# A PEER decoder layer: two of eight token blocks computed densely, one and a half summed on VectorE

## Chip, cores and metric

One core of one Trainium2 chip. The metric is the device time of one execution in microseconds (us). All data is float32.

## What is computed

For 1,024 tokens of width 1,024: one input projection, an RG-LRU branch, a gated-MLP branch, an output projection and a LayerNorm give x1. Then product-key retrieval (PEER): 16,384 experts, each one row of `peer_u` and one of `peer_v`; per token 8 heads choose 16 experts each.

```python
scores = jnp.einsum('thpd,hpnd->thpn', (xt @ wq).reshape(t, 8, 2, 128), sub_keys)
s1, i1 = lax.top_k(scores[:, :, 0], 16)
s2, i2 = lax.top_k(scores[:, :, 1], 16)
top_s, pos = lax.top_k((s1[..., :, None] + s2[..., None, :]).reshape(t, 8, 256), 16)
idx = take_along_axis(i1 * 128 + i2, pos)
gate = softmax(top_s)
h = einsum('thkd,td->thk', u_tab[idx], x1)
out = layer_norm(ALPHA * x1 + einsum('thk,thkd->td', gelu(h) * gate, v_tab[idx]))
```

## The kernel before

Tokens lie in 8 **blocks** of 128, one token per partition. The first half of the tokens (blocks 0 to 3) goes through all projections ahead of any retrieval. From then on retrieval is the backbone, and the projections of the second half are laid beside it.

A block has 8 heads of 16 experts. A head is two **half-heads** of `RING` = 8 slots, so there are 16 half-heads per block and 128 in all. For one half-head:

- GpSimd issues 8 gathers of `peer_u` rows and 8 of `peer_v` rows into rings `u_area` and `v_rows` (`gather`, L363). One gather brings 128 rows of 4 KB, 512 KB. A u slot may be refilled when its dot product is done (`u_used`), a v slot when its matmuls are done (`v_used`). The order is: u of this half-head, then v of the one before.
- VectorE makes 8 dot products with `x1_now` (`dots`, L1273), ScalarE a GELU (L546), VectorE the weights (L1280) and from each weight a diagonal matrix (`diagonals`, L1286), one half-head behind the dots.
- TensorE multiplies diagonal by v rows, two matmuls of 512 columns per slot, summed in two PSUM banks (L888).

VectorE also chooses the experts of the next head (`select`, L1220 to L1256, and `gate`). All of it is float32, and a float32 matmul shows as two records in the profile.

Each engine has a hand-written order: `phase(s)` puts one step of the second half's projections beside one half-head, on TensorE ahead of that half-head's combining. The steps are `a1` (v projection, beside block 0), `a2_step` (8 channel tiles of four steps, one step per half-head, blocks 1 and 2), `a3` (output projection, block 3) and `a4` (queries and scores of 16 key tiles, with VectorE's `top_keys`, blocks 0, 3 and 4). The first half's `a4` is beside block 0. Blocks 5 to 7 have no projection beside them. At the end of each block ScalarE copies the banks to `res` and VectorE does the last LayerNorm (`finish`).

## Time and profile before

| | us |
|---|---|
| timed runs | 3352.90, 3354.55, 3363.01 |
| median | 3354.55 |
| span of the profiled execution | 3360.6 |
| TensorE busy | 2932.9 (87%) |
| VectorE busy | 2398.5 (71%) |
| GpSimd busy | 2222.9 (66%) |
| ScalarE busy | 588.5 (18%) |
| data moved | 1181.25 MB |
| of it by gathers | 1073.87 MB |

The profiled execution's own time is known as its span, from the first to the last instruction; what lies around the span is not reported apart. "Busy" is the time in which an engine had an instruction in it. The mean granted TensorE clock is 0.933 of full speed.

### The profile page before, as it was taken

To read this page: it belongs to the slowest core of one execution; us is meant where nothing else is said; L and a number is where in the kernel's file an instruction comes from. 1 tells how busy PE (TensorE), PEld (TensorE's weight loads), DVE (VectorE), ACT (ScalarE), POOL (GpSimd) and SP (SyncE) were. 2 spreads that over 40 slices of the span, in tenths; PEclk is the share of its full clock that TensorE was granted. 3 is DMA by queue.
4 is the path that set the end of the run, shared out by engine and by line. 5 is a ranking of instruction groups with operands and counts; after the bars stand their busy time and mean duration, and the time that the engine had idled before them with its cause. 6 is when DMAs were issued, how large, how long until landed. Compare 5 with 4: busy or idle time off the path is not lost.

```text
span 3360.6 us, 34011 instructions
## 1 busy us (share of the span) xinstructions
PE 2932.9 (87%) x7424; PEld 1424.7 (42%) x7424; DVE 2398.5 (71%) x5988; ACT 588.5 (18%) x797; POOL 2222.9 (66%) x2120
## 2 busy tenths in 40 slices
PE   8999799998999999998979899877777777777777
PEld 7887444443444444443434444332333333333233
DVE  5555688867677767776777888867766766776764
ACT  4764101101222221111010111001110111111110
POOL 0000467777777777777677777777777777777775
PEclk9999899999999999999989999988988888888888
DMA  5223699999999999999999999999999999999997
GB/s 193 90 84 124 241 334 391 386 385 351 367 392 390 395 365 380 394 384 394 330 411 393 399 382 400 368 375 389 396 394 381 398 389 380 399 393 383 379 385 296
DMA packets 323022, 1181.25 MB, mean 351 GB/s; under 512 B 35840, under 2 KB 35840, under 8 KB 322944
## 3 DMA queue, kind: packets, MB, share of 16 engines
q0 software_dynamic: 294912, 1073.87, 83.2%
q1 hardware_dynamic: 25872, 98.62, 7.8%
q10 hardware_dynamic: 2160, 7.87, 0.6%
q8 instruction: 31, 0.51, 0.1%
q14 instruction: 47, 0.39, 0.0%
HBM read 1171.82 MB, written 8.39 MB: 351 GB/s over the span
## 4 chain that ended last, share of the span: by engine, by line
PE 62%; DMA 11%; DVE 9%; issue 7%; POOL 6%; DVEq 3%; ACT 1%; POOLq 0%; ACTq 0%; SPq 0%
PE ps L888 37%; PE ps L682 12%; DMA u_area<-peer_u_dram,id_now 11%; PE ps L691 6%; DVE u_area L1273 4%; POOL u_area L363 4%; PE ps L785 3%; DVEq L1279 2%; POOL v_rows L363 2%; PE ps L706 1%; DVE diag L1286 1%; PE ps L751 1%; PE ps L824 0%; PE ps L823 0%; PE ps L866 0%
## 5 line engine op out<-in xcount | busy, mean ns | idle before, releaser
L888 PE MATMUL ps<-v_rows,diag 128*128 128x512 f32 x4096 | 1926.6, 631 | 378.6 <-DVE diag L1286 378.5
L1273 DVE CUSTOM_DVE_ANT_0 u_area<-u_area,x_now 128x1024 f32<-128x1024 f32 x1024 | 1234.5, 1225 | 441.5 <-DMA u_area<-peer_u_dram,id_now 413.6
L888 PEld LDWEIGHTS ps<-v_rows,diag 128*128 128x128 f32 x4096 | 823.4, 203 | 1457.3 <-issue 1064.2
L363 POOL DMA_INDIRECT v_rows<-peer_v_dram,id_now x1024 | 1140.6, 1114 | 387.4 <-issue 275.6
L363 POOL DMA_INDIRECT u_area<-peer_u_dram,id_now x1024 | 1065.0, 1040 | 356.9 <-issue 256.4
L546 ACT ACT_TABLE_LOAD x98 | 125.7, 1283 | 1159.9 <-DVE hdot L1273 1147.3
L682 PE MATMUL ps<-x_area,w_area 128*128 128x512 f32 x640 | 279.9, 592 | 0.0
L1286 DVE TENSOR_SCALAR diag<-ident,wact 128x128 f32<-128x128 f32 x1024 | 220.9, 308 | 36.4 <-PE ps L888 20.3
L376 POOL CAST id_now<-ids 128x16 uint32 (+1 forms) x64 | 15.4, 241 | 349.1 <-DVE ids L1254 348.9
L682 PE MATMUL ps<-v_area,w_area 128*128 128x512 f32 (+1 forms) x512 | 221.4, 585 | 0.0
L682 PEld LDWEIGHTS ps<-x_area,w_area 128*128 128x128 f32 x640 | 121.0, 190 | 149.2 <-issue 149.2
L682 PEld LDWEIGHTS ps<-v_area,w_area 128*128 128x128 f32 x512 | 96.9, 190 | 116.9 <-issue 113.2
L691 PE MATMUL ps<-x_high,w_high 128*128 128x512 f32 x320 | 128.6, 402 | 0.0
L691 PE MATMUL ps<-x_high,w_low 128*128 128x512 f32 x320 | 124.7, 390 | 0.0
L691 PE MATMUL ps<-x_low,w_high 128*128 128x512 f32 x320 | 124.6, 389 | 0.0
L542 ACT ACT_TABLE_LOAD x56 | 71.8, 1283 | 281.8 <-DVE less L1238 281.6
L1082 DVE TENSOR_TENSOR w_low<-w_area,w_high 128x1024 fp32r<-128x1024 f32 x56 | 67.4, 1222 | 67.4 <-ACT w_high L419 67.1
L546 ACT ACTIVATE hact<-hdot 128x8 f32<-128x8 f32 x128 | 26.7, 209 | 501.1 <-DVE hdot L1273 500.0
L1273 DVE DVE_READ_ACCUMULATOR2_ANT hdot<- 128x1 f32 x1024 | 84.0, 82 | 0.0
L419 ACT ACTIVATE w_high<-w_area 128x1024 fp32r<-128x1024 f32 x56 | 58.9, 1053 | 42.2 <-PE ps L751 18.7
L691 PEld LDWEIGHTS ps<-x_low,w_high 128*128 128x128 f32 x320 | 60.1, 188 | 14.0 <-issue 1.9
L691 PEld LDWEIGHTS ps<-x_high,w_high 128*128 128x128 f32 x320 | 60.1, 188 | 13.8 <-issue 1.9
(165 smaller groups left out, 1895.5 us busy)
## 6 DMA issues: line engine op xcount, KB each, us to landing
w_area<-w_mix_dram SPq DMA_DIRECT2D x64, 512.0 KB, 6.6
w_area<-w_q_dram SPq DMA_DIRECT2D x32, 576.0 KB, 7.1
u_area<-peer_u_dram,id_now POOLq DMA_INDIRECT x1024, 6.6
v_rows<-peer_v_dram,id_now POOLq DMA_INDIRECT x1024, 6.5
w_area<-w_gb_dram SPq DMA_DIRECT2D x16, 640.0 KB, 5.7
w_area<-w_v_dram SPq DMA_DIRECT2D x16, 512.0 KB, 8.8
w_area<-w_out_dram SPq DMA_DIRECT2D x16, 512.0 KB, 8.2
ln_gb<-ln_dram SPq DMA_DIRECT2D x10, 512.0 KB, 12.5
```

Source lines behind the costliest of these rows:

```text
L363: eng.indirect_dma_start(ring[s], None, table, bass.IndirectOffsetOnAxis(ap=id_now[:, par, c * RING + s:c * RING + s + 1], axis=0)).then_i ...
L419: eng.activation(w_parts[j][0][:, :], w_slot[j][:, 0:TILE], ACT.Copy).then_inc(w_high, 1)
L542: eng.activation(expo[:, :], less[:, :], ACT.Exp).then_inc(exp_done, 1)
L546: eng.activation(hact[:, c, :], hdot[:, c, :], ACT.Gelu_apprx_tanh).then_inc(gelu_done, 1)
L682: mm = eng.matmul(ps[:, bank, lo:], w[:, k, :], rhs[:, k, lo:], start=(k == 0), stop=(k == KT - 1))
L691: mm = eng.matmul(ps[:, bank, :], w_parts[j][a][:, k * P:(k + 1) * P], x_parts[b][:, k, :], start=(k == 0 and a + b == 0), stop=(k == KT - ...
L785: mm = eng.matmul(ps[:, bank, :], lhs(k, b), wrow(k), start=(k == 0), stop=(k == KT - 1))
L888: mm = eng.matmul(ps[:, j, :], diag[:, s, :], v_ring[s][:, j * HALF:(j + 1) * HALF], start=False, stop=False, skip_group_check=True)
L1082: eng.tensor_tensor(w_parts[j][1][:, :], w_slot[j][:, 0:TILE], w_parts[j][0][:, :].bitcast(F32), ALU.subtract).then_inc(w_split, 1)
L1273: eng.tensor_tensor_reduce(u_ring[s], u_ring[s], x1_now[:, :], 1.0, 0.0, ALU.mult, ALU.add, hdot[:, c, s:s + 1]).then_inc(u_used, 1)
L1279: eng.drain()
L1286: eng.tensor_scalar(diag[:, s, :], ident[:, :], wact[:, s:s + 1], None, ALU.mult).then_inc(diag_ready, 1)
```

## The change

- **Fewer gathers.** Only blocks 0 to 5 (`NG` = 48 heads, `NH` = 96 half-heads, counted by H) are retrieved by gathers.
- **Blocks 6 and 7 dense.** Their 256 tokens are multiplied with all 16,384 experts, in 128 tiles i of 128 experts: `dense_u(i)` makes 8 matmuls of 256 columns from a 512 KB tile of the transposed `peer_u` (`u_t`), ScalarE a GELU (`tile_gelu`), VectorE a product with the gate matrix (`tile_gates`), and `dense_v(i)` 4 matmuls of 512 columns with a 512 KB tile of `peer_v`. TensorE runs `dense_v` three tiles behind `dense_u` (`AHEAD`); every buffer of a tile is four deep. The scheduling is hand-written: 5 or 6 tiles in each half-head from H = 73.
- **The gate matrix.** Gates of the chosen experts must stand at their expert's place, 0 elsewhere. VectorE chooses the experts of both blocks in 16 `pick`s (H = 51 to 65). Then 32 `spread` steps of 8 tokens (H = 67 to 72) build it: VectorE the gated one-hots of one key (`spread_left`), ScalarE those of the other (`spread_right`), TensorE 8 matmuls of 128 x 128 (`spread`), ScalarE the copy out (`spread_out`). SyncE stores it in 8 pieces of 2 MB in DRAM (`g_d`); for each 4 tiles one load of 512 KB reads it back in runs of 512 bytes.
- **Combining on VectorE.** From H = 72 all 8 slots, and in most of H = 18 to 47 two slots, are added up by VectorE (`combine`, multiply-add on 1,024 columns into `acc`) instead of by a diagonal and two matmuls (`by_vector`).
- **Diagonals on ScalarE** (`diagonals`), no longer on VectorE.
- **Second-half projections closer together:** `a2_step` takes three half-heads per channel tile (H = 16 to 40), `a3` H = 41 to 47, `a4` H = 48 to 59.
- Loops are written out with constants.

```diff
 QT = 2 * HEADS
-NG = NBLK * HEADS
+NGB = 6
+NG = NGB * HEADS
+NH = 2 * NG
+DB = NBLK - NGB
+DT = DB * P
...
+STAGE = 32
+NSTAGE = DT // STAGE
+DENSE_AT = 73
+AHEAD = 3
+def by_vector(H):
+    if H >= 72:
+        return RING
+    return 2 if 18 <= H < 48 and H % 16 >= 2 else 0
...
+def tiles_at(H):
+    n = NH - DENSE_AT
+    return range(NKEY * (H - DENSE_AT) // n, NKEY * (H - DENSE_AT + 1) // n) if H >= DENSE_AT else range(0)
+TILE_SLOTS = (1, 3, 5)
+TILE_BANKS = (6, 7, 0, 1)
...
+            for k in range(NSTAGE):
+                eng.wait_ge(spread_ev, (k + 1) * STAGE // SPREAD)
+                eng.dma_start(g_d[k], stage[k % 2][:, :, :]).then_inc(g_written[k % 2], 16)
+            eng.wait_ge(spread_mm, NSPREAD)
+            for i in range(NKEY):
+                if i >= 4:
+                    eng.wait_ge(du_mm, i - 3)
+                eng.dma_start(du[i % 4][:, :, :].rearrange("p k n -> p (k n)"), u_t[i]).then_inc(du_in[i % 4], 16)
+                if i == 0:
+                    for k in range(2):
+                        eng.wait_ge(g_written[k], 16 * NSTAGE // 2)
+                    eng.wait_ge(seeded, BPH)
+                    eng.wait_ge(u_used, BPH * HEADS * TOPK)
+                if i % 4 == 0:
+                    if i >= 8:
+                        eng.wait_ge(da_ready, i - 4)
+                    eng.dma_start(dgt[i // 4 % 2].rearrange("p k a t -> p k (a t)"),
+                                  g_d[:, :, i:i + 4, :].rearrange("k p a t -> p k (a t)")
+                                  ).then_inc(dgt_in[i // 4 % 2], 16)
+                if i >= 4:
+                    eng.wait_ge(dv_mm, i - 3)
+                eng.dma_start(dv[i % 4][:, :], peer_v[i * P:(i + 1) * P, :]).then_inc(dv_in[i % 4], 16)
...
+            for H in range(NH):
+                g, c = divmod(H, 2)
+                if c == 0:
+                    wait_alone(eng, ids_ready, g + 1)
+                    eng.tensor_copy(id_now[:, g % 2, :], ids[:, g % 2, :]).then_inc(id_copied, 1)
+                    wait_alone(eng, id_copied, g + 1)
+                if H and by_vector(H - 1) == RING:
+                    for s in range(RING):
+                        gather_u(H, s)
+                        gather_v(H - 1, s)
...
+            def diagonals(H):
+                if by_vector(H) < RING:
+                    eng.wait_ge(w_ready, H + 1)
+                for s in range(by_vector(H), RING):
+                    before = last_by_tensor(H, s)
+                    if before is not None:
+                        eng.wait_ge(v_used, by_tensor_through(before, s))
+                    eng.activation(diag[:, s, :], ident[:, :], ACT.Copy, scale=wact[:, H % 2, s:s + 1]
+                                   ).then_inc(diag_ready, 1)
...
+            def spread_right(q):
+                if q >= 2:
+                    eng.wait_ge(spread_mm, q - 1)
+                blk, t = divmod(q * SPREAD, P)
+                for k in range(SPREAD):
+                    eng.activation(right[q % 2][:, k, :], count[:, :], ACT.Square, scale=-1.0,
+                                   bias=by_pick[:, blk, 1, t + k:t + k + 1])
+                eng.drain()
+                eng.activation(right[q % 2][:, :, :], right[q % 2][:, :, :], ACT.Relu, scale=-1.0, bias=ones[:, :]
+                               ).then_inc(right_ready, 1)
+            def spread_out(q):
+                k, t = divmod(q * SPREAD, STAGE)
+                if t == 0 and k >= 2:
+                    eng.wait_ge(g_written[k % 2], 16 * (k // 2))
+                eng.wait_ge(spread_mm, q + 1)
+                bank = 2 + 2 * (q % 3)
+                eng.activation(stage[k % 2][:, :, t:t + SPREAD].rearrange("p a t -> p t a"),
+                               ps[:, bank:bank + 2, :].rearrange("p b (t a) -> p (b t) a", a=NKEY),
+                               ACT.Copy).then_inc(spread_ev, 1)
+            def tile_gelu(i):
+                if i >= 4:
+                    eng.wait_ge(da_ready, i - 3)
+                eng.wait_ge(du_mm, i + 1)
+                eng.activation(dg[i % 4][:, :], ps[:, TILE_BANKS[i % 4], 0:DT],
+                               ACT.Gelu_apprx_tanh).then_inc(dg_ready, 1)
...
+            def spread(q):
+                if q == 0:
+                    eng.wait_ge(pick_ev, DB)
+                if q >= 3:
+                    eng.wait_ge(spread_ev, q - 2)
+                eng.wait_ge(left_ready, q + 1)
+                eng.wait_ge(right_ready, q + 1)
+                for k in range(SPREAD):
+                    mm = eng.matmul(ps[:, 2 + 2 * (q % 3) + k // 4, (k % 4) * P:(k % 4 + 1) * P],
+                                    right[q % 2][:, k, :], left[q % 2][:, k, :], start=True, stop=True)
+                mm.then_inc(spread_mm, 1)
+            def dense_u(i):
+                eng.wait_ge(du_in[i % 4], 16 * (i // 4 + 1))
+                if i == 2:
+                    eng.wait_ge(out_ev, 1 + 5)
+                if i >= 4:
+                    eng.wait_ge(dg_ready, i - 3)
+                for k in range(KT):
+                    mm = eng.matmul(ps[:, TILE_BANKS[i % 4], 0:DT], du[i % 4][:, k, :],
+                                    x1t[:, k, HALF - DT:], start=(k == 0), stop=(k == KT - 1))
+                mm.then_inc(du_mm, 1)
+            def dense_v(i):
+                eng.wait_ge(dv_in[i % 4], 16 * (i // 4 + 1))
+                eng.wait_ge(da_ready, i + 1)
+                for blk in range(DB):
+                    for j in range(2):
+                        mm = eng.matmul(ps[:, 2 + 2 * blk + j, :], da[i % 4][:, blk * P:(blk + 1) * P],
+                                        dv[i % 4][:, j * HALF:(j + 1) * HALF],
+                                        start=False, stop=False, skip_group_check=True)
+                mm.then_inc(dv_mm, 1)
...
+                beside = SPREADS.get(H + 1, ())
+                for s in range(by_vector(H), RING):
+                    combine(H, s)
+                    if s < len(beside):
+                        spread(beside[s])
+            eng.wait_ge(spread_ev, NSPREAD)
+            for i in range(NKEY + AHEAD):
+                if i < NKEY:
+                    dense_u(i)
+                if i == AHEAD - 1:
+                    for blk in range(DB):
+                        for j in range(2):
+                            eng.matmul(ps[:, 2 + 2 * blk + j, :], ident_a[:, :],
+                                       x1[:, BPH - DB + blk, j * HALF:(j + 1) * HALF], start=True, stop=True)
+                if i >= AHEAD:
+                    dense_v(i - AHEAD)
...
+            def pick(n):
+                hd, blk = divmod(n, DB)
+                at = pair_of(1, BPH - DB + blk, hd)
+                under = choose(at, dgate[:, blk, hd * TOPK:(hd + 1) * TOPK])
+                if n == NPICK - 1:
+                    under.then_inc(picked_all, 1)
+                keys_of(at, picks[:, blk, :, hd * TOPK:(hd + 1) * TOPK])
...
+            def spread_left(q):
+                if q == 0:
+                    eng.wait_ge(pick_ev, DB)
+                if q >= 2:
+                    eng.wait_ge(spread_mm, q - 1)
+                blk, t = divmod(q * SPREAD, P)
+                cube = [P, SPREAD, P]
+                eng.tensor_tensor(left[q % 2][:, :, :], by_pick[:, blk, 0, t:t + SPREAD].unsqueeze(2).to_broadcast(cube),
+                                  count[:, :].unsqueeze(1).to_broadcast(cube), ALU.is_equal)
+                eng.drain()
+                eng.tensor_tensor(left[q % 2][:, :, :], left[q % 2][:, :, :],
+                                  by_pick[:, blk, 2, t:t + SPREAD].unsqueeze(2).to_broadcast(cube), ALU.mult
+                                  ).then_inc(left_ready, 1)
+            def tile_gates(i):
+                if i >= 4:
+                    eng.wait_ge(dv_mm, i - 3)
+                eng.wait_ge(dgt_in[i // 4 % 2], 16 * (i // 8 + 1))
+                eng.wait_ge(dg_ready, i + 1)
+                by_stage = lambda t: t.rearrange("p (k t) -> p k t", k=NSTAGE)
+                eng.tensor_tensor(by_stage(da[i % 4]), by_stage(dg[i % 4][:, :]), dgt[i // 4 % 2][:, :, i % 4, :],
+                                  ALU.mult).then_inc(da_ready, 1)
...
+            def combine(H, s):
+                w = wact[:, H % 2, s:s + 1]
+                b = block_of(H)
+                eng.wait_ge(v_in[s], 16 * (H + 1))
+                if VECTOR_BEFORE[H] + s == VECTOR_BEFORE[b * 2 * HEADS]:
+                    if TENSOR_BEFORE[(b + 1) * 2 * HEADS] > TENSOR_BEFORE[b * 2 * HEADS]:
+                        eng.tensor_scalar(acc[:, :], v_ring[s], w, None, ALU.mult).then_inc(combined, 1)
+                        return
+                    eng.tensor_scalar(acc[:, :], x1_of(b), ALPHA, None, ALU.mult)
+                eng.drain()
+                eng.scalar_tensor_tensor(out=acc[:, :], in0=v_ring[s], scalar=w, in1=acc[:, :],
+                                         op0=ALU.mult, op1=ALU.add).then_inc(combined, 1)
...
+                tiles = tiles_at(H)
+                behind = H - 1 if H and by_vector(H - 1) == RING else None
+                if p == 0 and 0 < b < BPH:
+                    take_block(b)
+                for s in range(RING):
+                    dot(H, s)
+                    if behind is not None and s == 2:
+                        weights(behind)
+                    if behind is not None and s >= 3:
+                        combine(behind, s - 3)
+                    if s in TILE_SLOTS and TILE_SLOTS.index(s) < len(tiles):
+                        tile_gates(tiles[TILE_SLOTS.index(s)])
+                if H and behind is None:
+                    weights(H - 1)
+                if b and p == 1 and b < 5:
+                    add_combined(b - 1)
+                phase(H)
+                if behind is not None:
+                    for s in range(5, RING):
+                        combine(behind, s)
+                        if s - 2 < len(tiles):
+                            tile_gates(tiles[s - 2])
+                elif H:
+                    for s in range(by_vector(H - 1)):
+                        combine(H - 1, s)
```

TensorE's order at its end. Before, the last three blocks are a loop of which this is the body's end (the register steps set the waits' values; `v_rows` are gathered rows, `diag` the diagonals):

```order
L888 MATMUL ps<-v_rows,diag 128x512 x112
L944 UNCONDITIONAL_BRANCH
L944 ISA
L876 MATMUL ps<-x1_now,ident_a 128x512 x2
L946 UNCONDITIONAL_BRANCH
L946 ISA
L886 ISA
L888 MATMUL ps<-v_rows,diag 128x512 x2
L885 REGISTER_ALU
```

Now, from the last `spread` on (`du` and `dv` are tiles of `u_t` and `peer_v`, `v_area` holds x1 transposed, `gg` and `rr` the gated activations):

```order
L1089 MATMUL ps<-left1_64,right1_66 128x128 x8
L1066 MATMUL ps<-v_rows,diag 128x512 x10
L1100 MATMUL ps<-v_area,du0_68 128x256 x8
L1100 MATMUL ps<-v_area,du1_69 128x256 x8
L1100 MATMUL ps<-v_area,du2_70 128x256 x8
L1161 MATMUL ps<-x_area,ident_a 128x512 x4
L1100 MATMUL ps<-v_area,du3_71 128x256 x8
L1109 MATMUL ps<-dv0_78,gg 128x512 x4
L1100 MATMUL ps<-v_area,du0_68 128x256 x8
L1109 MATMUL ps<-dv1_79,gg 128x512 x4
```

After H = 71 no matmul depends on a gather; only the tiles are left. SyncE's order of loads for them (DMA issues; `x1_next` and `x1_now` hold the gates now):

```order
L470 DMA gate_scratch<-stage1_77 128x4096
L475 DMA du0_68<-u_t_dram 128x1024
L484 DMA x1_next<-gate_scratch 128x8x128
L489 DMA dv0_78<-peer_v_dram 128x1024
L475 DMA du1_69<-u_t_dram 128x1024
L489 DMA dv1_79<-peer_v_dram 128x1024
L475 DMA du2_70<-u_t_dram 128x1024
L489 DMA dv2_80<-peer_v_dram 128x1024
L475 DMA du3_71<-u_t_dram 128x1024
L489 DMA dv3_81<-peer_v_dram 128x1024
L475 DMA du0_68<-u_t_dram 128x1024
```

The load of a `dv` tile stands ahead of the next tile's `du` in the same queue.

## Rows read from the trace of the kernel before

**Rows 1.** Windows by block: us; PE, PEld, DVE, ACT, POOL busy; clock; DMA share; GB/s

```profile
372.00:779.00 407.00, 392.23 (x1000) 183.14 (x1000) 323.15 (x1066) 43.23 (x69) 292.48 (x262) 0.97 0.98 371
779.00:1164.00 385.00, 370.14 (x877) 164.99 (x878) 279.79 (x630) 78.15 (x108) 283.67 (x265) 0.98 0.99 383
1164.00:1548.00 384.00, 372.50 (x886) 165.75 (x885) 279.79 (x629) 78.42 (x108) 285.77 (x265) 0.99 0.99 380
1548.00:1922.00 374.00, 343.00 (x833) 154.85 (x832) 286.27 (x757) 41.14 (x66) 274.63 (x256) 0.96 0.99 385
1922.00:2287.00 365.00, 309.85 (x737) 139.53 (x736) 293.54 (x912) 34.75 (x55) 281.58 (x265) 0.93 0.99 382
2287.00:2633.00 346.00, 259.51 (x515) 109.27 (x514) 241.26 (x560) 38.43 (x52) 262.59 (x265) 0.86 1.01 390
2978.00:3360.60 382.60, 281.93 (x566) 118.82 (x564) 242.80 (x558) 35.65 (x51) 270.68 (x268) 0.86 0.95 365
```

**Rows 2.** VectorE's copy of a block's rows, by tile: count, duration, first and last start

```profile
L1292 DVE COPY x_now<-x_next x7: 694/694/695, 779.3 to 2978.3; 128x1024 f32<-128x1024 f32 x7
```

**Rows 3.** Page, part 2: GB/s in 40 slices of 84 us

```profile
GB/s 193 90 84 124 241 334 391 386 385 351 367 392 390 395 365 380 394 384 394 330 411 393 399 382 400 368 375 389 396 394 381 398 389 380 399 393 383 379 385 296
```

**Rows 4.** Timeline of GpSimd in block 5: start, duration, [idle before]

```profile
2415.90 0.94 POOL L363 DMA_INDIRECT u_area<-peer_u_dram,id_now  x1 [0.30 <-issue]
2417.14 1.61 POOL L363 DMA_INDIRECT u_area<-peer_u_dram,id_now  x1 [0.31 <-issue]
```

**Rows 5.** Groups of TensorE by form: count, busy us, mean ns, idle before

```profile
L888 PE MATMUL ps<-v_rows,diag 128*128 128x512 f32 x4096 | 1926.6, 631 | 378.6 <-DVE diag L1286 378.5
L682 PE MATMUL ps<-x_area,w_area 128*128 128x512 f32 x640 | 279.9, 592 | 0.0
...
L831 PE MATMUL ps<-ws,v_st 128*128 x128 | 16.9, 275 | 0.0
...
L682 PE MATMUL ps<-v_area,w_area 128*128 128x384 f32 x32 | 10.7, 486 | 0.0
```

**Rows 6.** Groups of VectorE by form

```profile
L1273 DVE CUSTOM_DVE_ANT_0 u_area<-u_area,x_now 128x1024 f32<-128x1024 f32 x1024 | 1234.5, 1225 | 441.5 <-DMA u_area<-peer_u_dram,id_now 413.6 <-issue 4.7
L1286 DVE TENSOR_SCALAR diag<-ident,wact 128x128 f32<-128x128 f32 x1024 | 220.9, 308 | 36.4 <-PE ps L888 20.3 <-issue 3.5
...
L1082 DVE TENSOR_TENSOR w_low<-w_area,w_high 128x1024 fp32r<-128x1024 f32 x56 | 67.4, 1222 | 67.4 <-ACT w_high L419 67.1 <-issue 0.2
...
L1039 DVE MATCH_REPLACE8 ii<-top_v,ps 128x128 f32<-128x128 f32 x126 | 34.0, 281 | 0.3 <-issue 0.3
...
L978 DVE SCALAR_TENSOR_TENSOR res<-res,rstd,ln_gb 128x1024 f32<-128x1024 f32 x8 | 10.3, 1285 | 0.7
```

**Rows 7.** Timeline of VectorE: first and last instruction of one select

```profile
1319.23 0.43 DVE L1226 TENSOR_TENSOR cand<-top_v 128x256 f32 x1 [0.24 <-issue]
...
1325.23 0.17 DVE L1254 SCALAR_TENSOR_TENSOR ids<-picked 128x16 f32 x1 [0.18 <-issue]
```

**Rows 8.** A wait of VectorE in blocks 1 and 2, groups of 780 to 1548

```profile
L1027 DVE TENSOR_TENSOR xc<-xc,s_b 128x512 f32<-128x512 f32 x8 | 5.5, 693 | 31.1 <-ACT s_b L505 31.1
```

**Rows 9.** Groups of ScalarE by form

```profile
L546 ACT ACT_TABLE_LOAD x98 | 125.7, 1283 | 1159.9 <-DVE hdot L1273 1147.3 <-DMA x_scratch<-x_area 12.3
...
L413 ACT ACTIVATE x_high<-x_area 128x1024 fp32r<-128x1024 f32 x4 | 4.2, 1057 | 4.3 <-DMA x_area<-x_t_dram 4.0
...
L587 ACT ACTIVATE s_a<-ps 128x256 f32<-128x256 f32 x1 | 0.4, 384 | 9.9 <-PE ps L733 9.9
```

**Rows 10.** Four w_area loads issued back to back at 1619, by tile

```profile
DMA to landing us min/median/max: 5.2/6.8/9.6
```

**Rows 11.** Four more at 1674, by tile

```profile
DMA to landing us min/median/max: 6.6/10.1/13.4
```

**Rows 12.** W_area loads of 30 to 100 us, before any gather, by tile

```profile
DMA to landing us min/median/max: 3.1/3.5/4.8
```

**Rows 13.** Timeline of TensorE and ScalarE at the end

```profile
3344.63 6.17 PE L888 MATMUL ps<-v_rows,diag 128*128 128x512 f32 x14
```

More of the change, by code:

```diff
@@ L396, in _ @@
             for s in range(RING):
-                eng.wait_ge(v_in[s], 16 * 2 * NG)
+                gather_v(NH - 1, s)
+            for s in range(RING):
+                eng.wait_ge(v_in[s], 16 * NH)
         @block.scalar
@@ L639, in _ @@
-            final_std(0)
-            start_block(2)
-            with eng.Fori(4, 8) as c:
-                channel_tile(c)
-            final_std(1)
-            start_block(3, load=False)
-            for k in range(HEADS):
-                head(24 + k, last_block, 2 * k)
-                if k == 5:
-                    eng.wait_ge(x1_stored, 32)
-                    eng.wait_ge(taken, 4)
-                    load_next(4)
-            final_std(2)
-            start_block(4)
-            first_block(1)
@@ new lines, in _ @@
+            for H in range(NH):
+                b, p = divmod(H, 2 * HEADS)
+                tiles = tiles_at(H)
+                for i in tiles[:len(TILE_SLOTS)]:
+                    tile_gelu(i)
+                gelu(H)
+                if H:
+                    diagonals(H - 1)
+                if p == 0 and 0 < b <= 4:
+                    evacuate(b - 1)
+                    if b + 1 < BPH:
+                        load_next(b + 1)
+                phase(H)
+                for i in tiles[len(TILE_SLOTS):]:
+                    tile_gelu(i)
+                if H % 2 == 0 and H // 2 + 1 < NG:
+                    softmax_exp(H // 2 + 1)
+                if b and p == 6:
+                    final_std(b - 1)
+                if b and p == 8:
+                    store(b - 1, res)
+                if H == DENSE_AT - 1:
+                    evacuate(4)
@@ L674, in _ @@
+            final_std(NGB - 1)
+            store(NGB - 1, acc)
+            for k in range(DB):
+                dense_std(k)
+            eng.wait_ge(stored, 16 * NGB)
         @block.tensor
         def _(eng):
-            eng.sem_inc(v_used, RING)
             eng.sem_inc(mix_mm, 1)
@@ L1327, in _ @@
             gate(0)
-            def head(g, phase=None, step=0, chosen=True, first=False):
-                dots(g, 0)
-                if not first:
-                    diagonals(g - 1, 1)
-                if phase is not None:
-                    phase(step)
-                if chosen:
-                    select(g + LEAD)
-                dots(g, 1)
-                diagonals(g, 0)
-                if phase is not None:
-                    phase(step + 1)
-                if chosen:
-                    gate(g + LEAD)
@@ L1399, in _, with phase @@
-            diagonals(NG - 1, 1)
-            finish(NBLK - 2)
-            finish(NBLK - 1)
+            def phase(H):
+                for t in A4_FIRST[H] if H < len(A4_FIRST) else ():
+                    a4(0, t)
+                if A1_FROM <= H < A2_AT:
+                    a1(1, H - A1_FROM)
+                if A2_AT <= H <= A2_AT + A2_SPAN * CT:
+                    c, step = divmod(H - A2_AT, A2_SPAN)
+                    if step == 0 and c:
+                        a2_step(1, c - 1, 3)
+                    if c < CT:
+                        a2_step(1, c, step)
+                if A3_AT <= H < A4_AT:
+                    a3(1, H - A3_AT)
+                for t in A4_LATER.get(H, ()):
+                    a4(1, t)
+                for n in PICKS.get(H, ()):
+                    pick(n)
+                if H == PICKED + 1:
+                    pick_gates()
+                for q in SPREADS.get(H, ()):
+                    spread_left(q)
@@ L1404 @@
+            weights(NH - 1)
+            for s in range(RING):
+                combine(NH - 1, s)
+            moments(halves_of(acc), fin_var)
+            finish(NGB - 1, acc)
+            eng.wait_ge(dv_mm, NKEY)
+            for k in range(DB):
+                finish_dense(k)
 def kernel(**inputs):
```

505 lines of the change are left out of this document (270 added, 235 removed).

## The prediction

> **What bounds the kernel now.** I read the windows by block first, cut where VectorE copies a new block's rows; seven such copies lie between 779.3 and 2978.3 us [rows 1, 2]. Block 0 starts at 372 us, after the first half's projections. Blocks 0, 1 and 2 take 407, 385 and 384 us, with TensorE busy for 96 to 97% and the DMA share at 0.98 to 0.99: both are full. Block 5 has no projection beside it and still takes 346 us, with TensorE at 75%, a clock of 0.86 and a DMA share of 1.01. So 21.6 us per half-head is the floor of the gathers, and the projections lie on top of it. What DMA can do is seen in the slices: most lie at 380 to 400, the best at 411 GB/s [rows 3].
>
> Two things make that floor. A half-head gathers 16 x 0.524 = 8.39 MB, which at 411 GB/s is 20.4 us. And GpSimd issues a gather every 1.24 us (0.94, then 0.30 idle), sometimes 1.6 us long [rows 4]: 16 take 20 to 21 us. Fewer gathers relieve both. TensorE's groups give its prices: 279.9 us for 640 records is 0.437 us per record of 512 columns, two records per float32 matmul, so 0.875 us per matmul and 1.75 us per slot; 128 columns cost 0.132 us per record and 384 columns 10.7/32 = 0.334 us [rows 5].
>
> **What goes.** Blocks 6 and 7 have 256 of the 1,024 slots: 512 gathers, 268 MB and 256 x 1.75 = 448 us of TensorE go. VectorE's adds take over 24 x 8 = 192 slots (H = 72 to 95) and two slots in 28 earlier half-heads, 248 slots or 434 us. What comes is larger than it looks. Per tile, `dense_u` is 16 records of 256 columns; the trace has none, the nearest are 128 and 384 columns, 0.132 and 0.334, and I take the middle, 0.233: 3.73 us. `dense_v` is 8 records of 0.437: 3.50 us. So 7.23 us per tile, 925 us for 128. TensorE's total hardly falls; the gain must come from DMA and from how full each stage is. Tiles bring 128 x 1.05 = 134 MB, the gate matrix 17 MB out and 17 MB back: 100 MB less in all, 244 us at 411 GB/s if DMA alone counted.
>
> **The sum, stage by stage, against the span of 3360.6 us.**
>
> - *To block 0, and block 0*: 372 + 407. TensorE binds block 0 (128 x 1.75 + 192 matmuls x 0.875 + scores, about 410), and none of it changes. Diagonals leave VectorE (128 x 0.22 us [rows 6]); on ScalarE the first of them comes about 1.5 us later, behind the GELU and its table, and behind it wait TensorE's combining and then the v gathers. TensorE has its projection matmuls to do meanwhile, so 0; without that cover it is 1.5 us per half-head.
> - *H = 16 to 40, channel tiles in three half-heads instead of four.* A tile has 42 matmuls of 512 and 4 of 128 columns: 37.8 us. TensorE: 8 x 37.8 + 158 slots x 1.75 = 579 us; the same count gives 375 for block 1, which took 385, so 594. VectorE per half-head: 8 dots at 1.29 (10.3), a `select` of 6.2 us from 1319.23 to 1325.40 [rows 7] with its gate every second time (3.5), weights 0.2, in all 14.0. The rest of block 1's busy time (279.8 less 157 for dots, 28 diagonals, 56 selects) is 39 us for four channel tiles, 10 each. With two adds of 1.29 us (priced as the LayerNorm's multiply-add [rows 6]) and about 7 us of waits per tile (3.9 of it before L1027 [rows 8]) VectorE needs 22.6 us. DMA: (8.39 + 0.87) MB at 400 GB/s, 23.2. Three resources within 5%: 24.0 x 25 = 600.
> - *H = 41 to 47, `a3` in seven.* Loads and the x1 store are 8.4 MB over seven half-heads, so 9.6 MB each, 23.4 us at 411; block 3 ran at 23.4 with `a3` in eight. 25.5 x 7 = 178.
> - *H = 48 to 59, 16 key tiles in twelve.* VectorE: 14.0 + 16 x 4 x 5 x 0.28 (five instructions like L1039 for each of four blocks [rows 6]) / 12 = 7.5, + five picks of 6.0 / 12 = 2.5: 24.0. TensorE: 14.0 + 129/12 = 24.8. 26 x 12 = 312.
> - *H = 60 to 66, 11 picks.* VectorE 14 + 12 = 26 in five of them: 175 with the last two.
> - *H = 67 to 72, the spread.* ScalarE per step: 8 small instructions (0.384 at 256 columns, 1.057 at 1,024, so 0.27 at 128 [rows 9]), one of 1,024, one copy of 1,024, 0.2 of drain: 4.6 us, 32 steps 147 us. Before each group it waits for the GELU of that half-head, thus for VectorE's dots, and VectorE's one-hots are at most two steps ahead; I add 11 us per half-head: 213. TensorE (16 x 0.132 per step) and VectorE (2 x 1.22 [rows 6]) hide under it.
> - Together 2257 us to the first tile.
> - *Start of the tiles*: `du` of tile 1 waits for the last 2 MB of the gate matrix, then eight loads stand in one queue: 30 us.
> - *128 tiles.* The place that decides. SyncE issues `dv(i)` and right behind it `du(i+1)` when `dense_v(i-4)` ends. TensorE then has `dense_u(i)` and `dense_v(i-3)` to do, 7.23 us, and needs `du(i+1)`. If that lands L after the release, two tiles take L + 7.23. So the pace is (L + 7.23)/2, or 7.23 if L is smaller. Four loads issued back to back beside gathers landed after 5.2 at least, 6.8 in the median and 9.6 at most, and in another place 6.6, 10.1, 13.4 [rows 10, 11]; the second of four is near 6.3 and 8.9. With 0.5 us of issue and the gate load in every fourth tile I take L = 8.5: 7.87 us, 1007 us for 128. Bounds: 3.5 us, the load without gathers [rows 12], and 10.6, the worse median.
> - Beside it, per half-head of 5.6 tiles (43.8 us): VectorE 14.0 + 8 adds with drains 11 + tile products 2.4 = 27 us, GpSimd 20, DMA 15 MB = 36 us at 411. They hide, and would set the pace only if tiles went below 6.6 us.
> - *End*: now 10 us from the last matmul's end at 3350.8 to the span's end [rows 13]; then 8 adds and three LayerNorms after the last product: 25.
>
> 2257 + 30 + 1007 + 25 = **3319**, 42 us less than 3360.6. The profiled span stands 6 us above the median of the runs, 3354.55; taking the 42 off the median gives **3313 us**.
>
> The Trainium skill ("DMA: Bandwidth & Descriptors", Anatomy of one DMA) fits 2.0 us plus bytes/436e3 for a DMA on GpSimd's queue. Rows 12 agree (3.5 against 3.2 for 512 KB), rows 10 and 11 are two to three times that beside gathers. By the rule the pair of loads would land in 4.4 us and the tiles would run at 7.23: the sum would be 3237.
>
> **Rivals.**
>
> *Loads in time.* DMA asks for about 340 GB/s in this stage instead of 390, so loads may land sooner than beside full gathers. Then TensorE sets the pace: 925 us, span 3237, run **3231**. For it: every load of the first half landed in 3.5 us in the median. Against: gathers still come in bursts every 1.3 us. This is also what the rule above would give.
>
> *Loads late: slower.* The loop of release and landing decides from a pace of (3360.6 - 2257 - 30 - 25)/128 = 8.19 us on, which is L = 9.15. With the median of rows 11, L = 10.6, the pace is 8.9 and the span 3454, run **3448**. TensorE would show gaps of some 3 us ahead of every second `dense_u`, and the clock would sink towards the 0.93 of block 4. For it: `du` is second in the queue each time, third after a gate load in runs of 512 bytes. Against: the lighter load.
>
> *The stages before gain nothing.* VectorE at 94% of H = 16 to 40 and 92% of H = 48 to 59 may bind with its waits, since diagonals now wait behind ScalarE's GELU and its table load of 1.28 us [rows 9]. Two us per half-head over 44, and a spread at 45 us per half-head instead of 35.5, add 88 + 57: run **3458**; half of that, 3385. So the change would not do what it says: fewer bytes, no less time.
>
> **How the numbers follow.** Forecast 0.46 (3270 to 3345), loads in time 0.22, loads late 0.20, earlier stages slow 0.12. A measurement of this kernel can tell about 0.3% (10 us) from no change: same is 3344 to 3365. Faster: 0.22 + most of 0.46 = 0.67. Same: the edges of the forecast and of both slow cases, 0.08. Slower: 0.25. The range leaves out the outer halves of the slow cases and the lowest part of the fast one: 3200 to 3425.
>
> **What would show it.** GpSimd's gathers 1,536 instead of 2,048. H = 16 at 779, H = 41 near 1379, H = 60 near 1870, first `dense_u` near 2260. Pace of `dense_u` starts 7.9 us with small waits for `du`; 7.2 and no wait says loads in time; above 8.2 they are late. If TensorE waits instead for VectorE's products or ScalarE's GELU in the tiles, my account of what hides is wrong. If the first tile comes after 2330, the early stages are.

## The result, and the profile after

The changed kernel runs in 3478.34 us in the median of four runs (3469.25 to 3482.61), the kernel before on the same chip in 3358.78. The ratio is 1.034, with a 95% interval of 1.031 to 1.037. It is slower by 3.4%, where 1.2% faster was forecast, and the time lies outside the range. The profiled execution has a span of 3479.4 us at a granted clock of 0.935; my sum gave 3319 for it. 160 us are to be found.

First the page of the changed kernel: part 1, the DMA rows of part 2, then two of the costliest groups and the landings of the tile loads.

```profile
PE 2977.7 (86%) x8994; PEld 1677.8 (48%) x8994; DVE 2264.4 (65%) x4801; ACT 886.6 (25%) x1663; POOL 1765.5 (51%) x1595
...
DMA  5222799999999999999777799779988888888885
GB/s 191 95 97 92 293 348 386 399 367 372 373 389 378 360 359 374 396 382 378 272 265 273 284 330 350 288 283 352 335 318 314 333 328 306 304 306 325 314 321 180
DMA packets 320097, 1079.44 MB, mean 310 GB/s; under 512 B 32320, under 2 KB 65088, under 8 KB 318912
...
L1066 PE MATMUL ps<-v_rows,diag 128*128 128x512 f32 x2080 | 967.7, 622 | 242.8 <-ACT diag L710 184.7
...
L1100 PE MATMUL ps<-v_area,du 128*128 128x256 f32 x2048 | 508.4, 405 | 162.3 <-DMA du<-u_t_dram 161.9
...
du<-u_t_dram SPq DMA_DIRECT2D x128, 512.0 KB, 7.4
dv<-peer_v_dram SPq DMA_DIRECT2D x128, 512.0 KB, 5.9
```

The bytes did fall, but the row of GB/s shows three places where DMA is no longer used to the full: the four slices at 265 to 284 (slices 20 to 23 of 87 us, that is 1653 to 2001 us), two at 288 and 283 beside the spread, and the last third at 304 to 335. The kernel before had most slices of its last half at 380 to 400 [rows 3]. The work was lightened, and the engines wait instead. The two groups of TensorE name the two waits: for the diagonals of ScalarE, and for `du`.

GpSimd copies the row numbers of a head once every two half-heads, so the starts of its CASTs are a clock for the stages. They run some 18 us ahead of the half-head. They stand at even H alone, so the cuts at H = 67 and 73 are estimates from their neighbours. From them, and from the first and last `dense_u`:

| stage | forecast, us | measured, us | difference |
|---|---|---|---|
| to H = 16 (`x_now` copied at 777.6) | 779 | 778 | -1 |
| H = 16 to 39, channel tiles | 576 | 602.2 | +26 |
| H = 40 to 47 | 202 | 205.7 | +4 |
| H = 48 to 59, 16 key tiles | 312 | 376.0 | +64 |
| H = 60 to 66, picks | 175 | 176 | +1 |
| H = 67 to 72, the spread | 213 | 210 | -3 |
| from there to the first `dense_u` (at 2365.2) | 0 | 17 | +17 |
| first `dense_u` to the last product (ends near 3462) | 1037 | 1097 | +60 |
| end | 25 | 17 | -8 |

The stages before the tiles are late by 108 us, the tiles take 60 more, and the end takes 8 less; that is the 160. Four windows of the changed kernel, the columns as in [rows 1]: H = 16 to 40, H = 52 to 60 and about the spread (these two by GpSimd's clock), the tiles.

```profile
779.00:1381.00 602.00, 566.59 (x1345) 252.54 (x1346) 447.44 (x832) 191.40 (x350) 456.56 (x395) 0.97 0.98 373
1672.00:1943.00 271.00, 206.13 (x528) 96.52 (x528) 185.51 (x665) 40.09 (x98) 151.26 (x132) 0.87 0.75 268
2119.00:2340.00 221.00, 157.62 (x676) 96.66 (x676) 154.66 (x229) 183.70 (x374) 111.82 (x104) 0.91 0.84 308
2400.00:3454.00 1054.00, 909.25 (x2985) 586.08 (x2984) 558.13 (x883) 82.81 (x179) 383.43 (x361) 0.94 0.85 315
```

H = 16 to 40 is full: TensorE at 94%, DMA share 0.98. In H = 52 to 60 nothing is: TensorE 76%, VectorE 68%, DMA share 0.75. So the engines must be waiting for each other. The timelines of TensorE, VectorE and ScalarE over one half-head show how (start, duration, [idle before]):

```profile
1774.50 12.18 PE L1066 MATMUL ps<-v_rows,diag 128*128 128x512 f32 x28
1786.52 7.03 PE L862 MATMUL ps<-v_area,w_area 128*128 128x512 f32 x16
1793.38 1.05 PE L1046 MATMUL ps<-w_area,gg 128*128 128x128 f32 x8
1794.27 7.03 PE L862 MATMUL ps<-v_area,w_area 128*128 128x512 f32 x16
1801.14 1.05 PE L1046 MATMUL ps<-w_area,rr 128*128 128x128 f32 x8
1818.15 16.00 PE L1066 MATMUL ps<-v_rows,diag 128*128 128x512 f32 x32 [15.96 <-ACT diag L710]
...
1794.47 0.89 DVE L1252 MAX8 top_v<-ps 128x8 f32<-128x128 f32 x4 [16.14 <-PE ps L1046]
...
1808.08 1.22 DVE L1538 CUSTOM_DVE_ANT_0 u_area<-u_area,x_now 128x1024 f32<-128x1024 f32 x1
...
1864.67 0.89 DVE L1252 MAX8 top_v<-ps 128x8 f32<-128x128 f32 x4 [16.79 <-PE ps L1046]
...
1817.44 0.21 ACT L700 ACTIVATE hact<-hdot 128x8 f32<-128x8 f32 x1 [9.10 <-DVE hdot L1538]
1817.70 2.44 ACT L710 ACTIVATE diag<-ident,wact 128x128 f32<-128x128 f32 x8
```

Read it in the order of the arrows. TensorE combines until 1786.5, then makes the queries and scores of two key tiles (L862, L1046). VectorE needs the first scores and has waited 16.14 us for them; then come its keys, a `select` and eight dots, until 1817.4; ScalarE's GELU and diagonals follow, and TensorE, which has waited 15.96 us, combines for 16 us. In the next half-head, which has one key tile, both work at once. Then VectorE has again waited 16.79 us for the first scores of a pair, at 1864.67, behind another combining. So in every second half-head TensorE and VectorE take turns: 12 to 16 us of combining and 15.7 us of key tiles on the one, then 23 us of keys, `select` and dots on the other. From H = 50 on, by the starts of ScalarE's GELU, such a half-head takes 43 to 50 us and the one between 22 to 25.

In the tiles the timeline of SyncE's issues and TensorE's `dense_u` shows the loop that the prediction had described:

```profile
2400.99 0.33 SPq L489 DMA_DIRECT2D dv<-peer_v_dram  x1
2401.36 0.47 SPq L475 DMA_DIRECT2D du<-u_t_dram  x1
...
2404.25 3.60 PE L1109 MATMUL ps<-dv,gg 128*128 128x512 f32 x8
2410.79 3.72 PE L1100 MATMUL ps<-v_area,du 128*128 128x256 f32 x16 [2.94 <-DMA du<-u_t_dram]
```

`du(i+1)` goes out 0.37 us behind `dv(i)`, TensorE has 6.9 us of work, and waits 2.94 us. From the fourth `dense_u` (2393.91) to the last (3444.85) 124 tiles take 8.48 us each, above the 8.19 from which my slower rival decided. The matmuls and the landings of `du` by tile, 2400 to 3440 (durations as min/median/max):

```profile
L1100 PE MATMUL ps<-v_area,du x1968: 379/379/796, 2400.8 to 3438.9; 128*128 128x256 f32 x197
...
  DMA du<-u_t_dram: 342.4, 133
...
DMA to landing us min/median/max: 4.2/7.3/18.1
```

The wait total counts the weight load and the matmul both; over 2400 to 3454 they are 203.0 and 144.4. The matmul's 144.4 us, 1.16 per tile, is the idle time. TensorE's own work is 6.9 us per tile at the full clock, but it was busy for 909 us in that window, 7.33 per tile: with these waits the granted clock was 0.94. A matmul record of `dense_u` lasts 379 ns at the upper level (2.4 GHz). The longest, of 796 ns, stand behind waits of 7.1 and 7.7 us in stretches with a granted clock of 0.50, the lower level (1.2 GHz). 1.16 + 7.33 = 8.49, the measured pace within 0.01.

### The profile page after: what moved, and what is told of

Read it like the earlier page. It is cut to its first block, busy times and chain, and to the rows that moved or that the text cites. A ratio compares the mean times of both kernels' runs of the same rounds, so it can differ in the third digit from the quotient of the medians.

```text
span 3479.4 us, 32347 instructions
## 1 busy us (share of the span) xinstructions
PE 2977.7 (86%) x8994; PEld 1677.8 (48%) x8994; DVE 2264.4 (65%) x4801; ACT 886.6 (25%) x1663; POOL 1765.5 (51%) x1595
## 4 chain that ended last, share of the span: by engine, by line
PE 55%; DVE 15%; DMA 15%; issue 5%; ACT 3%; POOL 3%; DVEq 2%; ACTq 1%; SPq 0%; POOLq 0%
PE ps L1066 15%; DMA du<-u_t_dram 12%; PE ps L1100 10%; PE ps L1109 9%; PE ps L862 8%; PE ps L871 6%; DVE u_area L1538 6%; PE ps L965 3%; DMA v_rows<-peer_v_dram,id_now 2%; POOL v_rows L528 2%; ACT right L743 1%; PE ps L886 1%; DMA u_area<-peer_u_dram,id_now 1%; POOL u_area L518 1%; ACTq L745 1%
## 5 line engine op out<-in xcount | busy, mean ns | idle before, releaser
L528 POOL DMA_INDIRECT v_rows<-peer_v_dram,id_now x768 | 904.9, 1178 | 815.0 <-DVE acc L1563 438.4
L1066 PE MATMUL ps<-v_rows,diag 128*128 128x512 f32 x2080 | 967.7, 622 | 242.8 <-ACT diag L710 184.7
L518 POOL DMA_INDIRECT u_area<-peer_u_dram,id_now x768 | 831.8, 1083 | 307.2 <-issue 208.5
L1066 PEld LDWEIGHTS ps<-v_rows,diag 128*128 128x128 f32 x2080 | 408.3, 200 | 758.4 <-issue 517.0
L1538 DVE CUSTOM_DVE_ANT_0 u_area<-u_area,x_now 128x1024 f32<-128x1024 f32 x512 | 603.6, 1223 | 91.1 <-DMA u_area<-peer_u_dram,id_now 84.0
L1100 PE MATMUL ps<-v_area,du 128*128 128x256 f32 x2048 | 508.4, 405 | 162.3 <-DMA du<-u_t_dram 161.9
L1100 PEld LDWEIGHTS ps<-v_area,du 128*128 128x128 f32 x2048 | 410.7, 204 | 303.6 <-DMA du<-u_t_dram 214.6
L1563 DVE SCALAR_TENSOR_TENSOR acc<-v_rows,wact,acc 128x1024 f32<-128x1024 f32 x245 | 314.6, 1284 | 23.3 <-issue 1.6
L1538 DVE CUSTOM_DVE_ANT_0 u_area<-u_area,x_area 128x1024 f32<-128x1024 f32 x256 | 306.5, 1220 | 8.0 <-DMA u_area<-peer_u_dram,id_now 2.9
L862 PE MATMUL ps<-x_area,w_area 128*128 128x512 f32 x640 | 279.9, 592 | 0.0
L1109 PE MATMUL ps<-dv,rr 128*128 128x512 f32 x512 | 230.0, 592 | 0.0
L862 PE MATMUL ps<-v_area,w_area 128*128 128x512 f32 (+1 forms) x512 | 223.5, 590 | 0.7 <-ACT v_area L673 0.7
L862 PEld LDWEIGHTS ps<-x_area,w_area 128*128 128x128 f32 x640 | 121.0, 190 | 149.2 <-issue 149.2
L862 PEld LDWEIGHTS ps<-v_area,w_area 128*128 128x128 f32 x512 | 97.2, 192 | 116.7 <-issue 111.9
```

The lines of the kernel that those rows point to most:

```text
L518: eng.indirect_dma_start(u_ring[s], None, peer_u, bass.IndirectOffsetOnAxis(ap=id_now[:, H // 2 % 2, k:k + 1], axis=0)).then_inc(u_in[s], 16)
L528: eng.indirect_dma_start(v_ring[s], None, peer_v, bass.IndirectOffsetOnAxis(ap=id_now[:, H // 2 % 2, k:k + 1], axis=0)).then_inc(v_in[s], 16)
L862: mm = eng.matmul(ps[:, bank, lo:], w[:, k, :], rhs[:, k, lo:], start=(k == 0), stop=(k == KT - 1))
L1066: mm = eng.matmul(ps[:, j, :], diag[:, s, :], v_ring[s][:, j * HALF:(j + 1) * HALF], start=False, stop=False, skip_group_check=True)
L1100: mm = eng.matmul(ps[:, TILE_BANKS[i % 4], 0:DT], du[i % 4][:, k, :], x1t[:, k, HALF - DT:], start=(k == 0), stop=(k == KT - 1))
L1109: mm = eng.matmul(ps[:, 2 + 2 * blk + j, :], da[i % 4][:, blk * P:(blk + 1) * P], dv[i % 4][:, j * HALF:(j + 1) * HALF], start=False, stop ...
```

## The experiments

**Two suspects, apart.** The first edit gives each half-head one key tile, with the first 14 picks on the half-heads of H = 51 to 64 one by one:

```
-A4_LATER = {A4_AT + 2 * (t // 3) + (t % 3) // 2: [...] for t in range(A4_STEPS)}
-PICKS = {51: (0,), 53: (1,), 55: (2,), 57: (3,), 59: (4,), 60: (5, 6), ...
+A4_LATER = {A4_AT + t: [t] for t in range(A4_STEPS)}
+PICKS = {51 + n: (n,) for n in range(14)}
+PICKS[65] = (14, 15)
```

> The changed kernel (3478.34 us) with the 16 key tiles of the second half laid one to a half-head (H = 48 to 65) instead of three to two half-heads (H = 48 to 59), and the picks of blocks 6 and 7 spread one to a half-head. In the trace of the changed kernel H = 48 to 66 take some 555 us, and VectorE waits seven times, 72.9 us in all, for scores that TensorE makes in the same half-head. Theory (two key tiles in one half-head put VectorE behind TensorE's scores of that same half-head, and these behind the combining): with one each, top_keys works on scores of an earlier half-head, the wait goes, and the stretch needs about 26 us per half-head: 3400 to 3425. Rival (VectorE's work itself, key tiles and picks, fills the stretch): the work is the same, so 3465 to 3485.

Measured: 3401.83 us, 76.5 less than the changed kernel; ratio to before 1.012 [1.009, 1.014]. H = 48 to 59 took 282.6 us and not 376.0, H = 60 to 65 154 us and not 153, though they now hold the rest of the key tiles. H = 66 to 71, with the spread, gave 15 us back (213 against 198). The chain came apart too. What VectorE waited for scores and TensorE for diagonals in H = 48 to 65, first in the changed kernel (1567 to 2096 us), then in this run (1574 to 2011):

```profile
DVE top_v L1252 <- PE ps L1046: 102.1, 10, 16.8
PE ps L1066 <- ACT diag L710: 116.4, 11, 20.4
...
DVE top_v L1251 <- PE ps L1045: 16.6, 7, 3.3
PE ps L1065 <- ACT diag L709: 38.5, 8, 7.6
```

The stage was slow because of how the tiles were packed.

The second edit issues `du` three tiles ahead:

```
+            def load_du(j):
+                if j >= 4:
+                    eng.wait_ge(du_mm, j - 3)
+                eng.dma_start(du[j % 4]..., u_t[j]).then_inc(du_in[j % 4], 16)
+            for j in range(3):
+                load_du(j)
             for i in range(NKEY):
...
                 eng.dma_start(dv[i % 4][:, :], ...).then_inc(dv_in[i % 4], 16)
+                if i + 3 < NKEY:
+                    load_du(i + 3)
```

> The changed kernel with SyncE's order of loads alone altered: the du tiles run three tiles ahead of the dv tiles in the queue, instead of du(i+1) standing behind dv(i). Buffers, bytes and waits per load are the same. In the changed kernel a tile takes 6.9 us of TensorE and 8.5 us from tile to tile, and TensorE waits for du tiles. Theory (the du load is released too late by its place in the queue): the wait for du goes, 6.9 to 7.3 us per tile, 3290 to 3340. Rival (DMA cannot bring tiles, gates and gathers faster together, whatever the order): 8.3 to 8.6 us per tile, 3450 to 3485.

Measured: 3281.36 us, 197 less than the changed kernel, and 2.4% faster than before (0.976 [0.973, 0.978]). The tiles run at 6.94 us, one after the other. Its window of the tiles:

```profile
2400.00:3230.00 830.00, 826.50 (x2876) 547.91 (x2875) 541.43 (x871) 76.65 (x173) 386.79 (x353) 1.00 1.02 391
```

TensorE is full at a granted clock of 1.00, and DMA moves 391 GB/s where it moved 315. A single load now takes longer to land (12.0 us in the median, 20.5 at most, against 7.3 and 18.1), and nobody waits for it: 3.5 us of waits. The changed kernel had the bandwidth; it did not ask for it in time.

**The gate loads.** They are 512 KB each in runs of 512 bytes, and those of the two gate buffers land in 14.2 and 8.9 us in the median. The third run leaves all but the first two of 32 out (the gates of tiles 8 to 127 are then the old ones).

> The changed kernel with only the first two of the 32 loads of the gate matrix (left out: the gates of tiles 8 to 127, which are multiplied with the gates of tiles 0 to 7). Theory (queue order of du and dv): a gate load delays du only once in four tiles, so 8.0 to 8.3 us per tile, 3415 to 3450. Rival (the gate loads, 1,024 runs of 512 bytes each, clog the queue, landing after 9 to 18 us): the pace falls to 7.0 to 7.5, 3300 to 3350.

Measured: 3401.92 us, 1.012 [1.008, 1.015]: between theory and rival. The pace is 7.81 us. The loop stays, and the gate loads are worth 76 us of it. That was more than I had given them, and the next runs say how they act.

**Both edits together.**

> Both edits, the key tiles one to a half-head and du three tiles ahead. If each theory holds, the gains add up, since they lie in stretches one after the other: 3220 to 3280, below the kernel before (3358.78). If DMA is the floor of the tiles: 3385 to 3425.

Measured: 3209.99 us, 0.955 [0.952, 0.957]. The gains add up: 76.5 + 197 = 273.5 expected of 3478.3, 268 found. This version beats both kernels.

**How far ahead is far enough.** On the changed kernel, `du` two tiles ahead (`range(2)`, `load_du(i + 2)`):

> The changed kernel with the du load of tile i+2 issued behind dv(i), so each du is released one tile earlier than in the change and one later than in the run with three ahead. Theory (only the moment of release matters: a load of some 10 us released at one tile's end and needed at the next one's makes the gaps, two tiles of cover are enough): tiles at 6.9 to 7.0 us as with three ahead, 3275 to 3295 us, waits for du under 40 us. Rival (the queue's throughput beside gathers is short, and depth only spreads it): pace about half way between 8.5 and 6.9, 3350 to 3400 us.

Measured: 3345.28 us, 0.995 [0.993, 0.997], between the two and nearer the rival; TensorE's matmuls waited 43.4 us for `du`, 14 times. Two tiles of cover are not enough, so the theory in that form fell. The timelines of TensorE and of SyncE's queue show why:

```profile
2658.93 3.62 PE L1106 MATMUL ps<-v_area,du 128*128 128x256 f32 x16
2670.01 6.30 PE L1106 MATMUL ps<-v_area,du 128*128 128x256 f32 x16 [4.02 <-DMA du<-u_t_dram]
...
2720.89 3.62 PE L1106 MATMUL ps<-v_area,du 128*128 128x256 f32 x16
2730.62 3.72 PE L1106 MATMUL ps<-v_area,du 128*128 128x256 f32 x16 [2.68 <-DMA du<-u_t_dram]
...
2646.20 0.43 SPq L488 DMA_DIRECT2D x_next<-gate_scratch  x1
...
2652.61 0.43 SPq L475 DMA_DIRECT2D du<-u_t_dram  x1
```

These two waits are eight tiles apart, with none between. That is no general shortage, which would make each tile a little late, but single slow landings. The `dense_u` at 2670.01 waited for the `du` issued at 2652.61, 17.4 us before and the next one behind the gate load of 2646.20. All 14 waits stand at such a tile, whose `du` is the first behind a gate load. So I took the gate loads out of this order too:

> The changed kernel with du two tiles ahead and only the first two of the 32 gate loads (the gates of tiles 8 to 127 are left out). Theory (with two tiles ahead, 13.8 us of cover, only landings over 13.4 us still make a wait, and only the transfers beside a gate load take that long): no waits for du, tiles at 6.9 us, 3270 to 3290 us. Rival (two ahead is short of DMA throughput whatever the gate loads do): waits for du stay above 60 us, 3315 to 3345 us.

Measured: 3285.12 us, 0.977 [0.974, 0.979], a pace of 6.89, no wait for `du` in 2400 to 3240 us. Its landings by tile:

```profile
DMA to landing us min/median/max: 4.4/8.8/10.6
```

The slow landings come from the gate loads, and two tiles ahead are enough without them.

**First or second in the queue.** The rival in my prediction held that `du` was late because it stood behind `dv`. With the two lines swapped at the same release:

```
+                if i + 1 < NKEY:
+                    load_du(i + 1)
                 eng.dma_start(dv[i % 4][:, :], ...).then_inc(dv_in[i % 4], 16)
```

> The changed kernel with du(i+1) issued ahead of dv(i) at the same release (the end of dense_v(i-4)), so du is first of the pair in the queue and not 0.37 us behind. Theory (the moment of release and the spread of the landing times make the waits, not the place in the pair): du lands after 6.5 to 7.5 us in the median, pace 8.2 to 8.5, 3440 to 3480 us. Rival (being second in the queue is what makes du late, as my prediction's rival had it): landing near 6 us, pace 7.2 or less, 3280 to 3330 us.

Measured: 3435.24 us, 1.022 [1.019, 1.024]; landing 6.7 us in the median, pace 8.08. It is worth 43 us, slightly more than the theory gave (the pace and the time lie just under its ranges), and far from the rival's 3330: the place in the queue is the smaller part.

**What the moves to other engines bought**, all on the version with both edits (3210 us). Without the two adds per half-head on VectorE:

```
-    return 2 if 18 <= H < 48 and H % 16 >= 2 else 0
+    return 0
```

> Base is the version with one key tile per half-head and du three ahead (3210 us). The adds of two slots per half-head on VectorE in H = 18 to 47 go back to TensorE (56 slots, 98 us of TensorE). Theory (TensorE binds these stages): H = 16 to 40 from 25.1 to some 26.6 us per half-head, in all 3240 to 3270 us. Rival (VectorE binds them and the adds bought nothing): 3190 to 3215 us.

Measured: 3242.12 us, 32 more; H = 16 to 39 took 640 us and not 601, 26.7 per half-head, with TensorE busy for 97% of them. The adds paid for themselves: without them TensorE is what binds there.

The diagonals back on VectorE:

```
                 if H and behind is None:
                     weights(H - 1)
+                    diagonals(H - 1)
```

> Same base (3210 us). The diagonals of H = 0 to 71 are built on VectorE again, right behind the weights, not on ScalarE. Theory (VectorE is nearly full in H = 16 to 65, and 8 diagonals are 1.8 us there): 3230 to 3270 us, the half-heads of H = 16 to 65 longer by 0.5 to 1.3 us. Rival (the hop over ScalarE, a diagonal each 0.4 us behind its GELU, is what delays combining and gathers): faster, 3150 to 3200 us.

Measured: 3204.92 us (3200.45 to 3211.55), so no difference, and neither expectation held. H = 16 to 39 603 us against 601, H = 48 to 65 451 against 437, and from H = 66 to the first tile 271 against 286: 14 us are lost where VectorE is busy with keys and picks, and 15 come back in the spread, where ScalarE has less to do.

In the spread ScalarE has the most to do. Its groups in the 3210 us version, 2060 to 2290 us:

```profile
L748 ACT ACTIVATE right<-count,by_pick 128x128 f32<-128x128 f32 x256 | 77.1, 387 | 0.0
L761 ACT ACTIVATE stage<-ps 128x1024 f32<-128x1024 f32 x32 | 62.4, 1949 | 0.4 <-PE ps L1094 0.4
L751 ACT ACTIVATE right<-right,ones 128x1024 f32<-128x1024 f32 x32 | 36.7, 1148 | 2.2
```

176 us for 32 steps, 5.5 each. So VectorE built every second `right` itself:

```
+                if q % 2:
+                    eng.tensor_tensor(right[1][:, :, :], by_pick[:, blk, 1, t:t + SPREAD]..., count[:, :]..., ALU.is_equal)
```

> Same base (3210 us). Of the 32 spread steps every second one has its right one-hots built by VectorE in one comparison (1.22 us) in place of ScalarE's eight squares and a Relu (3.5 us). Theory (ScalarE binds the spread, 5.3 us per step with 1.95 of it the copy out): ScalarE's work in it falls from 170 to 115 us, the stage from 240 to about 205 us (then TensorE's combining and the wait for VectorE's dots), in all 3170 to 3190 us. Rival (the half-heads' own chain of dots, GELU and combining bounds H = 66 to 72): 3200 to 3212 us.

Measured: 3192.06 us (3187.96 to 3195.35), 0.950 [0.947, 0.953]: 18 us less, and 2 us above the theory's range. In the two traces the difference is 8 us (spans of 3198.2 and 3189.9), all of it ahead of the first tile. ScalarE's work in 2060 to 2290 fell by 46 us, from 192.6 to 146.6, as expected, but the spread, from its first one-hot to its last copy, took 203 us instead of 217, where 35 less was expected. ScalarE now waits 43.0 us for VectorE's dots and waited 20.5, and 15.9 us for the spread's products. So ScalarE alone did not bind the spread. Most of the work taken off it turned into waits on the half-heads' own chain of dots and products, as the rival had it. This is the fastest version that was run: 5% less than before the change, 8% less than the change.

## Why the prediction was wrong

**The pace of the tiles: the mechanism was right, the formula was fed a typical value.** I wrote the pace as (L + 7.23)/2 and took L = 8.5. Measured, the landing has a mean of 8.0 us, and the `du` is issued 0.4 us behind its release, together 8.4: L was right. TensorE's own part was 6.9, not 7.23, which should have made the tiles quicker, 7.66. But the loop takes at each tile the later of two ends: it starts at max(end of the last tile, release + landing). A landing that is 5 us early saves nothing beyond TensorE's pace, one that is 5 us late is paid. I put the landing times of the trace, read one by one in their order, through this rule (next = max(last, the one `lead` tiles before the last + 0.4 + landing) + 6.9, with 0.03 for 0.4 where `du` goes first), and beside it their mean alone. This was worked out afterwards from each run's own landings, so it explains the paces and does not forecast them. The measured pace is from the fourth `dense_u` to the last.

| version | tiles ahead | landing: mean, 90% below | pace from the mean | pace from the landings | measured |
|---|---|---|---|---|---|
| the change | 1 | 8.0, 12.4 | 7.66 | 8.13 | 8.48 |
| `du` first of the pair | 1 | 7.1, 12.6 | 7.0 | 7.8 | 8.08 |
| no gate loads | 1 | 7.3, 9.5 | 7.29 | 7.65 | 7.81 |
| two ahead | 2 | 9.8, 15.3 | 6.90 | 7.25 | 7.40 |
| two ahead, no gate loads | 2 | 8.2, 9.8 | 6.90 | 6.90 | 6.89 |
| three ahead | 3 | 12.6, 18.7 | 6.90 | 6.90 | 6.94 |

Each pace is reproduced to within 0.35 us, and the two with next to no waits to within 0.04. So of the 8.48, 0.47 is the spread of the landings and 0.35 is left over, about the 0.4 us per tile that TensorE was busy beyond 6.9, at a granted clock of 0.94, which the rule does not have. In the next three rows TensorE was busy 0.3, 0.2 and 0.1 us beyond 6.9 (granted clocks 0.95, 0.99 and 0.98), and the rule falls short by 0.3, 0.16 and 0.15. That the clock makes up this part was not tried by itself. The forecast's 7.87 came near the 7.66 of the mean. The rival "loads late" was what happened (8.48 against its 8.9), with the gaps and the lower clock that it described, but not by the L of 10.6 that I gave it: the typical landing was not late, single ones were. Of 141 us of waits 94 stand ahead of the `dense_u` of every fourth tile, whose `du` is third in the queue behind a gate load, as that rival had named. The gate loads are not all of it: without them the waits were still 85 us. Either miss alone would have done for no gain: with the tiles as forecast the span would be 3419, with the earlier stages as forecast 3371.

The fit in the Trainium skill ("DMA: Bandwidth & Descriptors", Anatomy of one DMA), for a DMA on GpSimd's queue, gave the estimate of 4.4 us for the pair. The trace has about that as the fastest landing of a `du` (4.2), not as its median (7.3), and the tiles did not run in time.

**H = 48 to 59: 26 us per half-head was a count of busy time.** VectorE's 24.0 and TensorE's 24.8 were near what they did (185.5 us of VectorE in eight half-heads is 23.2), but I took the larger of two loads as the pace, as if they overlapped. The table of the change gives two key tiles to every second half-head, and then TensorE's scores, VectorE's keys and dots, ScalarE's diagonals and TensorE's combining form one chain: 31.3 us per half-head in the mean. With one tile per half-head the same twelve run at 23.6, and all 18 of H = 48 to 65, which hold the same work in both versions, at 24.3 instead of 29.4. +64 us of the 160.

**H = 16 to 40** came at 25.1 against 24.0: three resources within 5%, and I left next to nothing for their waits on each other (VectorE's terms also add up to 22.2 and not 22.6). With the adds undone it runs at 26.7, so the step that VectorE's adds relieve TensorE was right. +26 us.

**Right:** block 0 (778 against 779), H = 40 to 47, H = 60 to 66; the diagonals on ScalarE at nothing. The spread was right as a sum, 210 against 213, by the luck of errors that cancelled: a copy of 1,024 from PSUM into the transposed stage takes 1.95 us where I had 1.06, a small instruction 0.387 where I had 0.27, and the 11 us per half-head added for waits were too much; the terms written down also add up to 4.5 us per step, not 4.6. **Start of the tiles:** the first `dense_u` came 17 us after H = 73 would have begun, which I had not counted: its `du` is issued at 2352.7, when the last spread product is done, and lands 12.4 us later. From it to the fourth, 29 us passed, where the forecast had 30 us and three tiles; the last three products behind the last `dense_u` took 10 us more than a tile's pace. With 124 tiles at 8.48 for 7.87 (+75) that makes the +60.

## What to carry to other kernels

Where a loop waits for the later of two things, price it with the whole spread of the landing times, not with their median or mean alone, and issue a load so early that the slowest landing seen is covered: here two tiles (13.8 us) were too few beside a gate load of 512-byte runs and three (20.7 us, against a slowest landing of 20.5) were enough. When work is moved between stages by a table, follow one half-head through all engines in both orders: a stage in which no engine is full may be a chain, and putting one piece instead of two between its links was worth 77 us here. The 100 MB that the change saves did not show as long as the remaining loads were asked for too late: the same bytes took 3478 us in one order of the work and 3210 us in another.

## What the runs showed of the hardware

- The same 512 KB load lands in 4.2 to 18.1 us beside gathers and gate loads, in 4.0 to 11.1 us beside gathers alone. Asked for earlier, each takes longer (a median of 7.3, 9.1 and 12.0 us for one, two and three tiles ahead) while the core moves more (315, 362, 391 GB/s).
- ScalarE's copy of 128x1024 out of PSUM into a destination with a stride of 32 elements took 1.95 us, a Relu of the same size in place 1.15 us.
- In the tiles of the change TensorE had 58 waits of 2.5 us in the mean, and the granted clock was 0.94; with three tiles ahead and 3.5 us of waits in all it was 1.00. With two ahead, a `dense_u` of 16 records behind a wait of 4.02 us took 6.30 us instead of 3.62, in a stretch with a granted clock of 0.50.
